# Products of the turned sample states in two groups of 32 array columns

## What was changed

The product of the second half (d = 1) is written to partitions 32 to 63 of the bank, the first half stays in partitions 0 to 31. So the two use different 32-column groups of the array, and each half keeps its own sum over the samples. After the eighth state of a head VectorE copies the second sum (32x257) to SBUF, adds the first to it, and normalises the result from SBUF. The signal that frees the bank (`done`) moves from the scaling by the reciprocal to this addition.

```diff
--- before.py
+++ after.py
@@ -1879,14 +1879,15 @@
         def normalise_head(dve, bank, n, floor, out, gate, done, g):
 
             s = st_m[0:n, :]
-            den = bank[0:n, MD:MD + 1]
+            dlink(nc.vector.tensor_copy(both, bank[n:2 * n, 0:MD + 1]))
+            nc.vector.tensor_tensor(out=both, in0=bank[0:n, 0:MD + 1], in1=both, op=ALU.add).then_inc(done, 1)
+            dve.wait_ge(done, g + 1)
+            den = both[:, MD:MD + 1]
             dlink(nc.vector.tensor_scalar(s[:, 0:1], den, -1.0, None, ALU.mult))
             dlink(nc.vector.scalar_tensor_tensor(out=s[:, 0:1], in0=den, scalar=s[:, 0:1], in1=floor,
                                                  op0=ALU.max, op1=ALU.max))
             dlink(nc.vector.reciprocal(s[:, 1:2], s[:, 0:1]))
-            ins = nc.vector.tensor_scalar(out, bank[0:n, 0:MD], s[:, 1:2], None, ALU.mult)
-            ins.then_inc(done, 1)
-            dve.wait_ge(done, g + 1)
+            dlink(nc.vector.tensor_scalar(out, both[:, 0:MD], s[:, 1:2], None, ALU.mult))
             dlink(nc.vector.bn_stats(bn_o[0:n, 0:6], out))
             dlink(nc.vector.bn_aggr(s[:, 2:4], bn_o[0:n, 0:6]))
             nc.vector.tensor_scalar(s[:, 4:5], s[:, 3:4], LN_EPS, None, ALU.add).then_inc(var_m, 1)
@@ -1975,6 +1976,7 @@
         w_stack = part(x_flat, XT + MD + 3 * H * R, [H, NB])
         n_in8 = rows_of(part(w_raw[:, RAWS - 1, :, :].rearrange("p k n -> p (k n)"), 0, [H, MD]), NB)
         va_s = [place(M0 + 4096 + h * (MD + 1), [MD + 1], R) for h in range(3)] + [place(M0 + 15244, [MD + 1], R)]
+        both = rows_of(part(xl_free, 7176, [MD + 1]), R)
         S_TURN, S_UPD, S_OUT = acc[3], acc[4], ps_c
         causal_s = keep_p[0:R, 0:R]
         (sm_in, sconv_out, hist_in, sx_turned, ks_turned, ks_copied, s_gate, late_in,
@@ -2216,8 +2218,8 @@
                 last.then_inc(u_done, 1)
                 pe.wait_ge(ct_copied, p + 1)
                 for d in range(2):
-                    last = nc.tensor.matmul(S_OUT[0:R, 0:MD + 1], q_spr[:, 2 * h + d, b * R:(b + 1) * R], ct[p % 2][:, d, :],
-                                            start=False, stop=b == NB - 1 and d == 1)
+                    last = nc.tensor.matmul(S_OUT[d * R:(d + 1) * R, 0:MD + 1], q_spr[:, 2 * h + d, b * R:(b + 1) * R],
+                                            ct[p % 2][:, d, :], start=b == 0 and d == 1, stop=b == NB - 1)
                 last.then_inc(inter_done, 1)
                 if p + 1 < HB:
                     tensor_state_turn(pe, p + 1)
```

## The program it belongs to

```python
num = jnp.einsum('bhts,bhsd->bhtd', s, v) + a_inter[..., None] * jnp.einsum('bhed,bhtd->bhte', C, q)
den = jnp.sum(s, axis=-1) + a_inter * jnp.einsum('bhd,bhtd->bht', n, q)
h = num / jnp.maximum(jnp.abs(den), jnp.exp(-m_t))[..., None]
...
C_new = a[..., None, None] * C + jnp.einsum('bhs,bhse,bhsd->bhed', w_s, v, k)
```

## Baseline

| what | value |
|---|---|
| time, median of 3 | 1756.68 us (1755.29 to 1756.7) |
| the profiled execution: its own time / its span | 1755.7 us / 1754.0 us |
| PE busy in the span | 1589.3 us (91%) |
| DVE / ACT / POOL busy | 864.9 / 542.6 / 676.8 us |
| granted TensorE clock, mean | 0.949 of full speed |
| 1420 to 1460 us: PE / DVE / ACT busy | 35.44 / 23.78 / 17.27 of 40 us |
| products of the turned states (L2219) | 1361.4 to 1505.9 us, 128 records |

### Its profile

One profiled execution on the slowest core, in us unless ns is written; L12 is line 12 of the kernel. 1 busy time (PEld: TensorE's weight loads), 2 busy tenths in 40 slices (PEclk: granted clock), 3 DMA queues, 4 the chain that ended last, 5 costly groups with the idle time before them and its releaser, 6 DMA issues.

```text
span 1754.0 us, 20838 instructions
## 1 busy us (share of the span) xinstructions
PE 1589.3 (91%) x7678; PEld 1190.7 (68%) x7678; DVE 864.9 (49%) x1408; ACT 542.6 (31%) x859; POOL 676.8 (39%) x446
## 2 busy tenths in 40 slices
PE   6899999999999679999999999999856988799995
PEld 4677775477799558677767776777534555577773
DVE  6500010099999835676476647824028666401224
ACT  5512223321222133323233333233223443321221
POOL 3655532133333336676645455533211111033331
PEclk8999999999999889999999999999966888899997
DMA  6545531223334257776735464443841553822222
GB/s 217 167 117 143 162 112 49 63 90 93 106 95 137 77 178 220 234 214 192 241 95 161 130 216 145 141 152 105 289 100 42 178 167 110 302 84 84 84 84 102
DMA packets 137716, 249.00 MB, mean 142 GB/s; under 512 B 26549, under 2 KB 59305, under 8 KB 134341
## 3 DMA queue, kind: packets, MB, share of 16 engines
q10 hardware_dynamic: 66928, 122.86, 22.5%
q1 hardware_dynamic: 54058, 73.02, 13.0%
q0 software_dynamic: 16640, 51.92, 10.3%
HBM read 204.09 MB, written 43.66 MB: 141 GB/s over the span
## 4 chain that ended last, share of the span: by engine, by line
PE 63%; DVE 23%; DMA 5%; ACT 4%; issue 2%; ACTq 1%; POOL 1%; SPq 1%; DVEq 0%; POOLq 0%
PE acc L457 11%; PE acc L459 11%; PE acc L458 10%; DVE arena L886 4%; DVE arena L887 4%; DVE keep L885 4%; PE acc L445 3%; PE acc L446 3%; PE acc L453 3%; PE acc L455 3%; PE acc L454 3%; PE ps_c L2219 2%; DMA arena<-z_prompt 2%; PE ps_a L1783 1%; PE acc L2193 1%
## 5 line engine op out<-in xcount | busy, mean ns | idle before, releaser
L408 POOL TENSOR_TENSOR w_lo<-w_raw,w_hi 128x1024 fp32r<-128x1024 f32 (+1 forms) x200 | 466.4, 2332 | 761.3 <-ACT w_hi L404 761.1
L457 PE MATMUL acc<-w_hi,x_hi 128*128 128x512 f32 (+1 forms) x1216 | 475.0, 391 | 21.8 <-DVE keep L913 18.1
L459 PE MATMUL acc<-w_hi,x_lo 128*128 128x512 f32 (+1 forms) x1216 | 465.4, 383 | 0.0
L458 PE MATMUL acc<-w_lo,x_hi 128*128 128x512 f32 (+1 forms) x1216 | 464.9, 382 | 0.0
L404 ACT CAST w_hi<-w_raw 128x1024 fp32r<-128x1024 f32 (+1 forms) x200 | 204.2, 1021 | 750.7 <-PE acc L446 709.6
L457 PEld LDWEIGHTS acc<-w_hi,x_hi 128*128 128x128 f32 x1216 | 230.3, 189 | 87.9 <-issue 20.0
L459 PEld LDWEIGHTS acc<-w_hi,x_lo 128*128 128x128 f32 x1216 | 229.6, 189 | 44.9
L458 PEld LDWEIGHTS acc<-w_lo,x_hi 128*128 128x128 f32 x1216 | 230.1, 189 | 42.2 <-issue 0.7
L445 PE MATMUL acc<-w_hi,x_hi 128*64 128x512 f32 (+1 forms) x368 | 141.3, 385 | 0.0
L446 PE MATMUL acc<-w_lo,x_hi 128*64 128x512 f32 (+1 forms) x368 | 140.9, 384 | 0.0
L453 PE MATMUL acc<-x_hi,w_hi 128*128 128x512 f32 x256 | 106.3, 415 | 2.1 <-DVE arena L1023 2.1
(11 more groups left out here) (467 smaller groups left out, 2087.7 us busy)
## 6 DMA issues: line engine op xcount, KB each, us to landing
w_raw<-in_w_in ACTq DMA_DIRECT2D x136, 512.0 KB, 3.7
w_raw<-in_w_out ACTq DMA_DIRECT2D x32, 512.0 KB, 3.6
z_prompt<-z_tile ACTq DMA_DIRECT2D x52, 256.0 KB, 2.4
arena<-z_prompt SPq DMA_DIRECT2D x4, 2088.0 KB, 10.8
w_raw<-in_w_mem_kv ACTq DMA_DIRECT2D x16, 512.0 KB, 4.1
arena<-q_sample POOLq DMA_DIRECT2D x32, 256.0 KB, 4.1
w_raw<-in_w_in ACTq DMA_DIRECT2D x16, 300.0 KB, 3.0
x_in<-in_x_prompt SPq DMA_DIRECT2D x4, 1024.0 KB, 5.0
```

Of the source, the lines that this page charges most:

```text
L408: nc.gpsimd.tensor_tensor(out=w_lo[:, c % 2, :, 0:w], in0=w_raw[:, c % RAWS, :, 0:w], in1=w_hi[:, c % 2, :, 0:w].bitcast(F32), op=ALU.subt ...
L457: nc.tensor.matmul(acc[m][:, 0:w], xh, wh, start=first, stop=False)
L458: nc.tensor.matmul(acc[m][:, 0:w], xh, wl, start=False, stop=False)
L459: last = nc.tensor.matmul(acc[m][:, 0:w], xl, wh, start=False, stop=end)
```

## Measured

New time over old: 0.9939, so faster.

| | before | after |
|---|---|---|
| time, median | 1756.69 us (1753.82 to 1758.79, 6 runs) | 1747.14 us (1741.24 to 1749.12, 6 runs) |
| ratio to before | | 0.9939, 95% interval 0.9919 to 0.9959 |
| profiled execution: its time / its span | 1755.7 / 1754.0 us | 1741.24 / 1739.6 us |
| PE / DVE busy | 1589.3 / 864.9 us | 1573.6 / 862.6 us |

The kernel became 0.61% faster, 10.7 us by the ratio. The profiled execution is the fastest of the six after, so the 14.4 us that its span is shorter are not all the change's; 3.4 us of them were there already when the first head's stage began (its first product, line 1765, starts at 1351.26 us before and at 1347.86 us after).

The account below looks back on a forecast made before the run. In the sample states' stage the prediction took the ring, with TensorE's four records per state on its path, as the bound. 3.6 + 8.6 - 0.9 = 11.3 us less gave 1745 us, range 1738 to 1754.

Parts of the forecast that it names:

- the ring: Sample states' stage: a state's products, next transposes, ScalarE's copy, products again; closes after 2.41 us, 0.45 us less predicted.
- 24 states beside three prompt heads: Sample states running beside prompt heads: 10.8 us possible, of which 8.6 us less was counted.
- 8 states alone: The last head's sample states: 0.45 us less per state, 3.6 us in all.
- That column groups run side by side: Products for the gathered values, in four groups: 16 records take 0.65 us, as long as 4 transposes, 0.66 us.
- Half the time for the products: Each sample state's four TensorE records: about 0.5 us in place of 0.98 with two groups, 0.45 us less.
- 80% of it beside the prompt heads: Of 10.8 us for 24 states, 8.6 us counted, since VectorE and ScalarE may become the limit.
- 0.9 us later for the last output: Last head's end: VectorE's added copy and addition, estimated 0.47 us each, delay its output; other heads have slack.
- The rest shifted forward as it is: Rest of the kernel: moves earlier unchanged, with no term of its own in the 11.3 us.
- The case for a slower kernel: State products: two groups run one after the other, each group change adds 0.1 us, giving 1761 us; slower: chance 0.04.

Follow-up runs that it names:

- second profile: The changed kernel run again, unedited, on the chip of the follow-up runs beside the kernel before: 1746.54 us, ratio 0.9939.

## Afterwards

### Why the prediction was right, and where its sum was off

The main cause of the 10.7 us is that the two products of a state run at the same time once they are in different 32-column groups of the array. In the states of the last head, which run alone, the step from the products to the next transposes fell from 0.98 to 0.56 us and the ring from 2.41 to 1.98 us. With both products back in one group, and all else of the change kept, the step was 0.99 us again, the ring 2.42 us and the time 1755.27 us (0.9984 of before, where the change has 0.9939). With both in one group but at different columns of the bank the step was 0.99 us too, so it is not the adding onto the same sums that made them wait. By the ratios some 8 of the 10.7 us go with the second group; where the other 2.8 us, whose interval almost reaches none, come from was not located. With four groups the step fell further, to 0.35 us, and the time to 1740.73 us.

Point by point, from the traces of two executions of the changed kernel against the one of before:

| term | predicted us | first profile | second profile |
|---|---|---|---|
| 24 states beside three prompt heads | -8.6 | -8.3 | -10.3 |
| between these heads | 0 | -0.3 | -0.6 |
| 8 states alone, up to the bank's release | -3.6 | -2.7 | -1.7 |
| from there to the first product of the output projection | +0.9 | +2.3 | +1.3 |
| from there to the end | 0 | -1.6 | -1.6 |
| sum | -11.3 | -10.5 | -13.0 |

Single executions differ by some us, so the table tells sizes only. That the sum came so close is partly luck: the states alone and the last output together gave 2.3 us less than forecast in either profile, and the rest of the kernel from the output projection on gave 1.6 us that were not in the sum. The terms are differences of the starts of the same products in the two traces: for the first row from line 1783's first to line 1794's first, which enclose a head's eight states, in each of the three heads, 24.89 + 26.18 + 26.18 = 77.25 us before, 25.07 + 21.05 + 22.84 = 68.96 us in the first profile after. With one group in place of two the same three stretches took 77.01 us. The other rows join on: to line 1783's first of the next head, to line 297's first, to line 457's first, to the end.

- *That column groups run side by side*, read from the products for the gathered values (16 records in 0.65 us), was right, and carried over from four groups to two.
- *Half the time for the products, about 0.5 us in place of 0.98, or 0.45 us less per state*: 0.56 us, and 0.43 us less in the ring.
- *80% of it beside the prompt heads, because VectorE and ScalarE may take over there*: the size was met, 8.3 and 10.3 us for 8.6, but not for that reason, so this is luck. At the higher clock a ring beside a prompt head shrank by 0.43 us (2.41 to 1.98, 3.10 to 2.67) or 0.37 us (2.68 to 2.31), so about as much as one alone. VectorE's waits stretched none of them, as here, where the ring closes in 1.99 us (kernel after, second head):

```profile
1404.51 0.63 PE L2221 MATMUL ps_c<-arena,between 128*32 128x257 f32 x4
...
1406.09 0.47 PE L2216 MATMUL acc<-x_lo,x_hi 128*128 128x256 f32 x2 [0.36 <-DVE mem_kv L2259]
1406.50 0.63 PE L2221 MATMUL ps_c<-z_tile,between 128*32 128x257 f32 x4
```

What cost part of the gain is the lower clock at the start of some heads, where a step took 1.00 us with two groups and 1.85 us with one. A head in which no state ran there took 24.89 us before and 21.05 and 21.37 us after, so 3.5 to 3.8 us less, where eight rings of 0.43 us make 3.4. In all, 6 and 7 of the 32 states had a step above 0.8 us in the two profiles after, and 4 a step above 1.1 us before. With four groups VectorE did become the limit at the place shown: the ring there stayed at 1.98 us, where alone it was 1.78.
- *8 states alone, 3.6 us* was mis-sized; it measured 2.7 and 1.7 us. The first of the eight gains nothing, because the second's update product waits for VectorE, which is then normalising the prompt head: that product comes 19.77 and 19.78 us after the third head's first product of line 1794, and 19.65 us before. From it to the last state's products it took 16.04 us before, 13.82 and 14.85 us after, so 2.2 and 1.2 us less and not six rings of 0.43 us. Behind the wait (2.86 us before, 3.86 and 3.87 us after) the clock was near the lower level: in the 4.7 us from that product on its mean was 0.64 before, 0.55 and 0.50 after. At that level a state's products took 1.07 us in place of 0.63, and two states ran there in the first profile (the second for a part, 0.94 us), three in the second. The start of it, before and after:

```profile
1489.20 0.47 PE L2214 MATMUL acc<-x_lo,x_hi 128*128 128x256 f32 x2 [2.86 <-DVE mem_kv L2257]
1489.60 1.60 PE L2219 MATMUL ps_c<-z_tile,between 128*32 128x257 f32 x4
```

```profile
1476.88 0.77 PE L2216 MATMUL acc<-x_lo,x_hi 128*128 128x256 f32 x2 [3.86 <-DVE mem_kv L2259]
...
1477.58 1.07 PE L2221 MATMUL ps_c<-z_tile,between 128*32 128x257 f32 x4
```

- *0.9 us later for the last output*: its store was issued 0.78 us later, counted from VectorE's first instruction on the last sum (4.57 us before, 5.35 after), close to the forecast. What the sum did not have is the store itself, 4.20 us before, 5.55 and 4.47 us after. It took 2.86 us with one group and 6.00 us with four. When it was issued, the DMA engines were still full: their mean busy share was 1.00 in its first 4 us in the first profile after, and 0.74 in its first 1.4 us with one group. That the states' own stores hold it up fits this, but was not tried; loads (`arena<-mix_prompt`, `arena<-in_norm_post`) were issued on the same queue before it too.
- *The rest shifted forward as it is* was off by 1.6 us, in the kernel's favour. The granted clock in the first 4 us of the output projection shows it (before, after, and with one group):

```profile
1526.30:1530.30 4.00, 3.95 (x12) 3.14 (x13) 0.06 (x1) 0.59 (x1) 2.38 (x1) 0.65 0.96 381
```

```profile
1513.50:1517.50 4.00, 3.99 (x18) 3.30 (x19) 0.06 (x1) 0.55 (x1) 2.40 (x1) 1.00 0.98 396
```

```profile
1531.20:1535.20 4.00, 4.00 (x12) 3.16 (x13) 0.06 (x1) 0.52 (x1) 2.37 (x1) 0.67 0.97 392
```

The column behind the busy times is the granted clock: 0.65 and 0.67 with the slow ring, so mostly the lower level, and 1.00 with two groups, in both profiles. From the first product of the output projection to the end it took 227.65 us before, 227.72 us with one group, 226.09 us after. Why the clock stands where it does at that moment was not tried.

The case for a slower kernel, that two groups run one after the other and a change of group costs 0.1 us, did not come: at the same clock no step with two groups was longer than with one.

### What to carry to other kernels

Where several narrow products lie on the path, and each has at most 32 columns of weights, put their outputs into different 32-partition quarters of the bank and add the sums once, off the path: here two groups gave 0.43 us per state for 0.83 us of VectorE's work per head. Look in the trace for a place that already does so, and take its rows as the price. Then ask what waits next: here the wait for VectorE's update, the lower clock behind it, and the store of the result together took 2.3 us of the forecast back.

### What the runs showed of the hardware that was not expected

- The weight loads of the second group do not wait for the first group's products: four loads within 0.14 us, where one group's four were spread over 0.57 us. The Trainium skill (TensorE: Matmul & The Clock Gate, "Part 3: Packing small matmuls"), in its list of what overlaps, says that weight loads overlap with running products only where the row group differs. Here all loads use all 128 rows and differ in columns alone, so the trace disagrees with that line, and the measurement decides.
- The same section of the Trainium skill (there "Measured speedup vs the span model") has the span of such a pack as one product's duration plus about 4 ns for each further tile. By that the step with two groups would be an estimated 0.49 us, half of 0.98; 0.56 us was measured.
- With the faster ring in one stage, the granted clock differed in another: in the first 4 us of the output projection it was 0.65 before and 0.67 with one group, and 1.00 in both profiles after and with four groups, which goes with 1.6 us of the gain. What links the two was not tried. Shortly behind the start of a prompt head, where TensorE waits 0.93 us at a time for ScalarE's copies between short products, it fell to 0.52 and 0.50 in two heads before, and the step from a state's products to the next transposes was 1.85 us there, so the same products cost nearly twice as much; with two groups it was 1.00 us.
